# Expert dots of the last token tile: second operand read from SBUF instead of PSUM

**Profiler page.** One profiled execution on the slowest core, in us unless ns is written; L12 is line 12 of the kernel. 1 busy time (PEld: TensorE's weight loads), 2 busy tenths in 40 slices (PEclk: granted clock), 3 DMA queues, 4 the chain that ended last, 5 costly groups with the idle time before them and its releaser, 6 DMA issues.

```text
span 2379.8 us, 30517 instructions
## 1 busy us (share of the span) xinstructions
PE 1949.2 (82%) x10334; PEld 815.0 (34%) x10334; DVE 1640.2 (69%) x3898; ACT 313.1 (13%) x675; POOL 1291.0 (54%) x1562
## 2 busy tenths in 40 slices
PE   5999999897889978878886788996776766776677
PEld 4444444534556775323331133331111111111111
DVE  2898899665544388666667876577787786767642
ACT  1112233521121121110000101010000000000000
POOL 1343333144443245666667766666666666666674
PEclk8999999999999989999999999999999999999899
DMA  9786787797787569999999999999999999999997
GB/s 332 263 271 210 247 280 247 232 350 240 257 278 244 185 225 383 404 389 404 402 387 378 392 404 404 402 389 390 377 370 368 378 358 382 363 369 366 376 381 282
DMA packets 264649, 794.62 MB, mean 334 GB/s; under 512 B 33328, under 2 KB 64788, under 8 KB 263992
## 3 DMA queue, kind: packets, MB, share of 16 engines
q0 software_dynamic: 191008, 680.63, 76.9%
q1 hardware_dynamic: 73504, 112.20, 13.7%
HBM read 781.60 MB, written 11.11 MB: 333 GB/s over the span
## 4 chain that ended last, share of the span: by engine, by line
PE 28%; POOL 27%; DVE 16%; issue 13%; DMA 9%; another core or an unknown queue 6%; ACT 1%; SPq 0%; PEld 0%; POOLq 0%; DVEq 0%; PEldq 0%; ACTq 0%
POOL arena L1022 27%; PE banks L1047 11%; DVE arena L2981 5%; PE banks L1349 3%; DMA arena<-in_peer_v,arena 2%; PE banks L1480 2%; DMA arena<-in_cache_v 2%; DMA arena<-in_peer_u,arena 2%; PE banks L1684 2%; DMA arena<-in_w_ada 2%; DVE arena L2196 1%; PE banks L1225 1%; PE banks L1232 1%; DVE arena L2201 1%
## 5 line engine op out<-in xcount | busy, mean ns | idle before, releaser
L1684 PE MATMUL banks<-arena 128*32 128x512 f32 x2048 | 906.9, 625 | 302.7 <-DMA arena<-in_peer_v,arena 204.1
L2981 DVE CUSTOM_DVE_ANT_0 arena<-arena,banks 128x1024 f32<-128x1024 f32 x496 | 601.8, 1216 | 261.6 <-DMA arena<-in_peer_u,arena 187.3
L1022 POOL DMA_INDIRECT arena<-in_peer_v,arena x520 | 501.4, 964 | 305.1 <-issue 157.7
L1022 POOL DMA_INDIRECT arena<-in_peer_u,arena x520 | 504.8, 971 | 220.9 <-issue 152.6
L1684 PEld LDWEIGHTS banks<-arena 128*32 128x32 f32 x2048 | 178.1, 112 | 948.2 <-issue 528.3
L1047 PE MATMUL banks<-arena 128*128 128x128 f32 (+6 forms) x1352 | 352.0, 417 | 8.9 <-DVE arena L2259 2.7
L1753 ACT ACTIVATE arena<-banks 128x512 f32<-128x512 f32 (+12 forms) x360 | 154.5, 429 | 1163.1 <-remote 263.2
L998 POOL DMA_DIRECT2D arena<-in_cache_k x256 | 137.8, 538 | 282.5 <-DVE arena L2201 184.8
L1047 PEld LDWEIGHTS banks<-arena 128*128 128x128 f32 (+1 forms) x1352 | 216.6, 195 | 146.0 <-issue 129.2
L998 POOL DMA_DIRECT2D arena<-in_cache_v x256 | 138.4, 541 | 224.5 <-PE banks L1349 169.0
L2196 DVE TENSOR_TENSOR arena<-arena 128x512 f32<-128x512 f32 x256 | 175.0, 684 | 20.1 <-DMA arena<-scratch_queries 17.5
(11 more groups left out here) (307 smaller groups left out, 1615.8 us busy)
## 6 DMA issues: line engine op xcount, KB each, us to landing
arena<-in_cache_k POOLq DMA_DIRECT2D x256, 256.0 KB, 3.5
arena<-in_cache_v POOLq DMA_DIRECT2D x256, 256.0 KB, 4.3
arena<-in_w_ada SPq DMA_DIRECT2D x12, 2048.0 KB, 14.1
arena<-in_w_in SPq DMA_DIRECT2D x10, 2048.0 KB, 13.5
arena<-in_peer_wq SPq DMA_DIRECT2D x16, 1024.0 KB
arena<-in_peer_u,arena POOLq DMA_INDIRECT x520
arena<-in_peer_v,arena POOLq DMA_INDIRECT x520
scratch_gates<-arena SPq DMA_DIRECT2D x16, 256.0 KB, 3.7
```

The source lines that it names most:

```text
L1022: nc.gpsimd.indirect_dma_start(gathered[:, j, :], None, tables[kind[0]][:, :], OFF(ap=index, axis=0)).then_inc(row_in[j], 16)
L1684: ins = mm(acc[u][32 * j:32 * (j + 1), :], spread[:, n % 2, b, :], gathered_row(("v", t, x))[:, 512 * u:512 * (u + 1)], start=x < 4, stop= ...
L2981: release(nc.vector.tensor_tensor_reduce(out=row, in0=row, in1=h2[:, t, :] if x < WIDE_AT else h2_wide, scale=1.0, scalar=0.0, op0=MUL, op ...
```

**Starting point.**

| what | value |
|---|---|
| median of 3 timed runs | 2316.6 us |
| span of the profiled execution (its own time, longer than the timed runs) | 2379.8 us |
| VectorE busy | 1640.2 us (69%) |
| GpSimd busy | 1291.0 us (54%) |
| TensorE busy | 1949.2 us (82%) |
| dots that read PSUM (line 2981) | 496, 601.8 us, mean 1216 ns |
| U gathers (line 1022) | 520, 504.8 us, mean 971 ns |
| V gathers (line 1022) | 520, 501.4 us, mean 964 ns |

**Computes.**

```python
def peer_ffn(h, wq, keys1, keys2, u_tab, v_tab):
    ...
    idx = jnp.take_along_axis(cand_i, pos, axis=-1)      # (tokens, 8 heads, 16)
    gate = jax.nn.softmax(top_s, axis=-1)
    u_e = u_tab[idx]                                     # rows of 1024 f32
    v_e = v_tab[idx]
    act = jax.nn.gelu(jnp.einsum('td,thkd->thk', h, u_e).astype(f32))
    return jnp.einsum('thk,thkd->td', (gate * act).astype(h.dtype), v_e)
```

**Modification.** A tuple names the tiles whose dots read the PSUM copy, and the last tile (3) is not in it. For that tile the ScalarE copy, the dots' wait for it and the release of the two banks are left out, and all its 128 dots read `h2[:, 3, :]` from SBUF.

```diff
+WIDE_TILES = (0, 1, 2)
...
-                if x % SLOTS == 1 and 0 < x // SLOTS < NT:
+                if x % SLOTS == 1 and 0 < x // SLOTS and x // SLOTS in WIDE_TILES:
                     widen(x // SLOTS)
...
-                if n % PH == PH - 1:
+                if n % PH == PH - 1 and n // PH in WIDE_TILES:
                     for u in range(2):
                         dve.sem_inc(bank_free[JOB[f"wide{n // PH}_{u}"][0]], 1)
...
-                    if x == WIDE_AT:
+                    if x == WIDE_AT and t in WIDE_TILES:
                         for u in range(2):
                             full(dve, f"wide{t}_{u}")
                     release(nc.vector.tensor_tensor_reduce(
-                        out=row, in0=row, in1=h2[:, t, :] if x < WIDE_AT else h2_wide, scale=1.0, scalar=0.0,
+                        out=row, in0=row, in1=h2[:, t, :] if x < WIDE_AT or t not in WIDE_TILES else h2_wide, scale=1.0, scalar=0.0,
                         op0=MUL, op1=ADD, accum_out=gelu[:, at:at + 1]), ("u", t, x))
```

**Forecast.** The prediction took GpSimd, issuing two row gathers per dot, to set the last tile's pace. From about 2316 us, some 33 of 45 us of gather delay reaching the end, and about 1 us saved, gave 2349 us, range 2326 to 2370 us.

**Effect.** New time over old: 1.0095, so slower.

The changed kernel takes 2339.16 us (median of 4 runs, 2332.54 to 2348.84) beside 2318.97 us for the kernel before on the same chip (4 runs, 2314.88 to 2321.65): a ratio of 1.0095, 95% interval 1.0076 to 1.0113, so 18 to 26 us slower.

A forecast was written before the change was run, and what follows sets the result against it.

The forecast's parts named there:

- VectorE gains and loses nothing itself: Last tile's dots on VectorE: each takes 1.22 us whether its second operand lies in PSUM or in SBUF.
- The 1 us that it took off for the copy and its waits: Last tile: leaving out two ScalarE copies and a wait for the banks saves about 1 us off the path.
- GpSimd's gathers grow: Last tile: a gather started inside an SBUF dot seems to begin its 0.94 us of work only near the dot's end.
- the hold: Gathers delayed by the last tile's other 124 dots now reading SBUF: 0.36 us a dot, 45 us in all.
- what is absorbed: Last tile: part of the 45 us falls into GpSimd's pauses; about three quarters, some 33 us, reaches the end.
- twelve pauses of GpSimd: Last tile, 390 us from its start to the last gathers: GpSimd's real waits, 38.6 us in total, from the DMA side.
- it hardly waits for a dot to free a row: GpSimd in the last tile: almost no waiting for rows to be freed; its real waits come from the DMA side.
- The way to the other side: Last tile: pauses are the transfers' own limit, delayed issues only shorten them; about 2316 us; chance within 0.3% was 0.10.

**Why the prediction was right, and which term was mis-sized.**

**Right: VectorE gains and loses nothing itself.** The prediction had the dot at 1.22 us in either form; it measured 1217 ns with a PSUM input and 1225 ns without, and VectorE waits for U rows in both. The 1 us that it took off for the copy and its waits is not shown: with the copy kept the kernel took 2332.68 us, and the two intervals overlap.

**Right: GpSimd's gathers grow, and this makes the kernel slower.** The prediction took from the four SBUF dots at the tile's opening that a gather begun in such a dot works only near the dot's end. In the changed kernel 117 of the 119 gathers begun in a dot of the stretch fit this.

**Mis-sized: the hold.** The prediction put it at 0.36 us a dot, 45 us over 124 dots, the mean of three tile openings of four dots each. It measured 0.115 us a gather, 30 us over some 262 gathers or 0.24 us a dot. The hold goes by where in a dot a gather begins, and the three openings alone ranged from 0.1 to 0.58 us a dot, so twelve dots were a small sample.

**The right size by luck, for a wrong reason: what is absorbed.** The prediction let 12 us of the hold vanish in twelve pauses of GpSimd, 38.6 us in the tile, which it put down to the DMA side; the profile's row for them says only `remote` and names no DMA. Those were not the kernel's: the kernel before, profiled a second time, has none, and its span is 2313.4 us and not 2379.8 us. What takes up the hold is a wait that the prediction put at almost nothing, for a row buffer to come free ("it hardly waits for a dot to free a row"): in an undisturbed execution GpSimd runs ahead of the transfers, at 404 GB/s, until the 12 row buffers are all in use, and waits for one (18.1 us in 333 us, 17.5 us of it until a product, not a dot, has released one). These waits shrink to 1.3 us under the change, landings come after 6.6 us in place of 10.3 us, and the idle time falls by 0.044 us a gather, 12 us a tile. That this is also 12 us, as predicted, is luck: another wait supplies it, and as a share it is two fifths of the hold and not a quarter. So 30 - 12 = 18 us is left, and the forecast of 33 us was too large by the size of the hold. The measured 2339.16 us, 20 us above the kernel before, lies in the lower third of the forecast range, 2326 to 2370 us.

**The way to the other side was half there.** The prediction's strongest counter-case was that the transfers set the pace and absorb the delays. They do set it before the change, but with only 0.044 us a gather to spare. With every second dot on SBUF the hold is 0.053 us a gather and the kernel loses only 4 us (ratio 1.0016, 1.0003 to 1.0029); with all of them the hold is 0.115 us, and GpSimd becomes the limit: the chain that ended last lies wholly on it, where it lay 38% on transfers before.

**What to carry to other kernels.**

Where VectorE works beside a GpSimd that issues gathers, look in the timeline for gathers that last until a VectorE instruction with two SBUF inputs ends; here one operand in PSUM took the hold away, and instructions of half the length cut it from 0.115 to 0.072 us a gather. Such instructions are not the dots alone: in the kernel before, a gather begun in a `TENSOR_TENSOR` with both inputs in SBUF took up to 1.46 us. Price such a delay against what the delayed engine has to spare, here 0.044 us a gather: the first 12 us were free, and everything beyond went to the end. And a profile whose span is well above the timed runs (2379.8 us beside 2316.6 us) is taken again before its waits are put into a sum.

**What was not expected of the hardware.**

- The hold needs, with few exceptions, the gather's beginning. A gather that was 0.43 us old when a dot began ran its usual 0.94 us, and the dot its usual 1.23 us, although both ran side by side for 0.51 us. Of the 99 gathers of the changed kernel, from 1927 to 2260 us, that begin outside a dot and in which a dot begins, 90 took 0.95 us at most; eight (1.02 to 1.25 us) begin inside another VectorE instruction with both inputs in SBUF, and one took 2.26 us, for which no reason is shown. Of three gathers that begin within the first 0.04 us of a dot two were not held either, and their dots took 1.25 and 1.30 us, the only ones of the stretch above 1.23 us. The Trainium skill, "SBUF — State Buffer", section "SBUF: two separate sides", states that of a VectorE instruction with two SBUF inputs and a GpSimd instruction that reads SBUF the one that starts first has the shared port pair for its whole instruction, and the other fully blocks. For this gather and dot the trace differs, and the measurement decides.
- With each dot cut into halves, two gathers begun in a first half were held to the end of the second (1.87 and 1.86 us), and one that began 0.25 us ahead of two halves was held through both (2.35 us in place of 0.94), although one half ends and the next begins in between.
- Slower issue made each gather land sooner, after 6.6 us in place of 10.3 us, while the rate fell from 404 to 383 GB/s: the longer time to landing went with the faster kernel.
